# First projection unit in two parts, attention mask moved to VectorE, key gathers paced

## What was changed

The first unit runs k-tiles 0 to 3 of all five jobs and then 4 to 7 of all, in five banks. Its results are copied out of PSUM unscaled and scaled later in SBUF. All squares are ScalarE's, in four large instructions, and VectorE adds them in three halvings. The mask of the first attention is added by VectorE in the instruction that also takes the maximum (as a minimum of negated scores), and the exponential has a scale of -1. The gather of key page p waits for job 9 + p to be done, and the loads of two pooling matrices go in between.

```diff
@@ gpsimd
-            low_half_squares()
...
-            pages_of(0, "k", 0, 8, flat(kpage), s_k[0][0])
-            pages_of(0, "k", 8, 16, flat(kpage0), s_k[0][1])
+            for p in range(16):
+                pool.wait_ge(job_done, JOB0[U_V] - 1 + p)
+                if p in (6, 11):
+                    g = p // 5 + 1
+                    pool.wait_ge(pm_ps, g - 1)
+                    load(poolm[g % 2], ...)
+                keys = kpage[:, p:p + 1] if p < 8 else kpage0[:, p - 8:p - 7]
+                pages_of(0, "k", p, p + 1, flat(keys), s_k[0][p // 8])
@@ tensor
+            def first_unit():
+                pe.wait_ge(wlo_ready, 1)
+                for ks in (range(4), range(4, KT)):
+                    for J in range(JOB0[U_U + 1]):
+                        n, form, what, c0, w, i = JOBS[J]
+                        for k in ks:
+                            pe.wait_ge(h_ready, 2 * (k + 1))
+                            for m, (wt, act_) in enumerate(((whi_v[0], h_hi), (whi_v[0], h_lo), (wlo_v[0], h_hi))):
+                                last = pe.matmul(first_bank(J)[0:w, 0:256], act_[:, k, c0:c0 + w], wt[:, k, :],
+                                                 start=(k == 0 and m == 0), stop=(k == KT - 1 and m == 2))
+                        if ks[0]:
+                            last.then_inc(job_done, 1)
...
-                    if J == JOB0[U_U] + 3:
+                    if J == JOB0[U_U] + 7:
                         token_sums()
...
-                    for m in range(2):
-                        pe.matmul(pp[2 + i % 2][0:w, 512 * m:512 * m + 512], ident_r[0:w, 0:w], mask0r[j][0:w, :],
-                                  start=True, stop=False)
                     for m in range(2):
                         last = pe.matmul(pp[2 + i % 2][0:w, 512 * m:512 * m + 512], q0[64 * m:64 * m + 64, h, c0:c0 + w],
-                                         k0[64 * m:64 * m + 64, h, TS:N0], start=False, stop=True)
+                                         k0[64 * m:64 * m + 64, h, TS:N0], start=True, stop=True)
...
-            SUM_AT = (5, 1, 1)
+            SUM_AT = (8, 1, 1)
@@ vector
+            def unscaled(J):
+                n, form, what, c0, w, i = JOBS[J]
+                dve.wait_ge(job_done, J + 1)
+                dve.tensor_copy(u0[0:w, i, 0:256], first_bank(J)[0:w, 0:256]).then_inc(job_free, 1)
+            def scale_first():
+                for i, (_, w) in enumerate(TOK0):
+                    dve.tensor_scalar(u0[0:w, i, 0:256], u0[0:w, i, 0:256], rt[0][0:w, i:i + 1], None, ALU.mult)
...
-                    sv = pp[2 + u][0:w, :].rearrange("p (m n) -> p m n", m=2)
-                    dve.tensor_reduce(st[0:w, 2 * u:2 * u + 2], sv, AX.X, ALU.max, negate=True).then_inc(p0["m"], 1)
+                    for m in range(2):
+                        s_ = pp[2 + u][0:w, 512 * m:512 * m + 512]
+                        dve.tensor_tensor_reduce(out=s_, in0=s_, in1=masks0[j][0:w, :], scale=-1.0, scalar=-3 * NEG,
+                                                 op0=ALU.add, op1=ALU.min,
+                                                 accum_out=st[0:w, 2 * u + m:2 * u + m + 1]).then_inc(p0["m"], 1)
@@ scalar
+            def input_squares():
+                for i in range(2):
+                    for src, c0, w in half(0):
+                        act.activation(sq[0][:, 4 * i:4 * i + 4, c0:c0 + w], src[:, 4 * i:4 * i + 4, 0:w],
+                                       ACT.Square).then_inc(n_sq, 1)
...
-                    act.wait_ge(p0["m"], i + 1)
...
                     for m in range(2):
-                        last = act.activation(e_p[u][m][0:w, :], pp[2 + u][0:w, 512 * m:512 * m + 512], ACT.Exp,
+                        act.wait_ge(p0["m"], 2 * i + m + 1)
+                        last = act.activation(e_p[u][m][0:w, :], pp[2 + u][0:w, 512 * m:512 * m + 512], ACT.Exp, scale=-1.0,
```

More of the change, by code:

```diff
@@ L315, in build @@
         u0 = at("u0", W_QKV + 5968, 2560)[:, :].rearrange("p (i f) -> p i f", i=5)
-        mask0 = [at("mask00", W_T, 2 * SEQ, F32R), at("mask01", W_QKV + 5968, SEQ, F32R)]
-        mask0r = [mask0[0][:, 0:SEQ], mask0[0][:, SEQ:2 * SEQ], mask0[1][:, :]]
+        mask0 = [at("mask00", W_T, 2 * SEQ), at("mask01", W_QKV + 5968, SEQ)]
+        masks0 = [mask0[0][:, 0:SEQ], mask0[0][:, SEQ:2 * SEQ], mask0[1][:, :]]
         k1_at = (0, 4 * N1, 4 * N1 + 4 * NG)
@@ L391, in build @@
         n_sq, n_sum, n_v, n_root, n_r, n_hi, rt_ps = (sem(f"n_{n}") for n in ("sq", "sum", "v", "root", "r", "hi", "rt"))
-        n_low_half, n_total, r_sum, r_v, r_root = (sem(n) for n in ("n_low_half", "n_total", "r_sum", "r_v", "r_root"))
+        n_total, r_sum, r_v, r_root = (sem(n) for n in ("n_total", "r_sum", "r_v", "r_root"))
         up_relu, up_hi = sem("up_relu"), sem("up_hi")
@@ L433, in build, with first_bank @@
         SUMS = [0, 2 * KT, 3 * KT, 4 * KT]
-        SQUARES = [0, KT, 2 * KT]
-        TOTAL = [4, 0, 0]
+        SQUARES = [0, 4, 4 + KT]
+        TOTAL = [0, 0, 0]
+        def first_bank(J):
+            return bank[J if J < 4 else 7]
         def half(f):
@@ L519, in pages_of @@
                     cached(dst[:, p - p0_, :], kind, p, s)
[L521 to L530, removed]
             flat = lambda t: t.rearrange("p g t n -> p g (t n)")
@@ L547, in _ @@
             pool.wait_ge(row_ready, 1)
-            pages_of(0, "k", 0, 8, flat(kpage), s_k[0][0])
-            pages_of(0, "k", 8, 16, flat(kpage0), s_k[0][1])
+            for p in range(16):
[3 more added lines that the diff above has]
+                    pool.wait_ge(pm_ps, g - 1)
+                    load(poolm[g % 2], a["poolm"][:, 4 * N1 * g:4 * N1 * (g + 1)].rearrange("p (i n) -> p i n", i=4),
+                         s_pm[g % 2])
+                keys = kpage[:, p:p + 1] if p < 8 else kpage0[:, p - 8:p - 7]
+                pages_of(0, "k", p, p + 1, flat(keys), s_k[0][p // 8])
             pool.wait_ge(job_free, JOB0[U_K])
@@ L552, in _ @@
             store(a["o_v0"], v0[:, 4, :])
[L553 to L556, removed]
             pool.wait_ge(pm_ps, 3)
@@ L797, in scores @@
                         pe.wait_ge(m_ready, 2 * i + 2)
-                    if i == 2:
-                        pe.wait_ge(s_m0[1], 16)
-                    for m in range(2):
-                        pe.matmul(pp[2 + i % 2][0:w, 512 * m:512 * m + 512], ident_r[0:w, 0:w], mask0r[j][0:w, :],
-                                  start=True, stop=False)
                     for m in range(2):
                         last = pe.matmul(pp[2 + i % 2][0:w, 512 * m:512 * m + 512], q0[64 * m:64 * m + 64, h, c0:c0 + w],
-                                         k0[64 * m:64 * m + 64, h, TS:N0], start=False, stop=True)
+                                         k0[64 * m:64 * m + 64, h, TS:N0], start=True, stop=True)
                     last.then_inc(p0["s"], 1)
@@ L829, in product @@
                     last.then_inc(p0["pv"], 1)
-                pe.wait_ge(m0_ready, 1)
-                pe.wait_ge(s_m0[0], 16)
                 scores(0)
@@ L907, in prompt1 @@
                 pe.wait_ge(s_m1, 16)
+                pe.wait_ge(m0_ready, 1)
                 pe.wait_ge(qb_ready, 8)
@@ L955, in _ @@
             NORM_U = (U_U, U_M, U_K1, U_M1)
-            SUM_AT = (5, 1, 1)
+            SUM_AT = (8, 1, 1)
             NORM_START = {JOB0[n]: f for f, n in enumerate(NORM_U)}
-            dense(U_U, U_V + 1)
+            first_unit()
+            dense(U_U + 1, U_V + 1)
             pool_(0)
@@ L1107, in add_square @@
                 total = sq[f][:, TOTAL[f], 0:NORM_W[f]]
-                dve.wait_ge(n_sq, SQUARES[f] + (2 * (k - 3) if f == 0 else k + 1))
+                dve.wait_ge(n_sq, SQUARES[f] + k + 1)
                 ins = dve.tensor_tensor(total, total, sq[f][:, k, 0:NORM_W[f]], ALU.add)
-                if k == KT - 1 and f:
+                if k == KT - 1:
                     ins.then_inc(n_total, 1)
@@ L1113, in add_square, with input_squares @@
                     link(ins)
[L1115 to L1119, removed]
+            def input_squares(step):
+                if step == 2:
+                    dve.wait_ge(n_sq, 4)
+                n = 2 ** step
+                ins = dve.tensor_tensor(sq[0][:, 0:n, :], sq[0][:, 0:n, :], sq[0][:, n:2 * n, :], ALU.add)
+                if step:
+                    link(ins)
+                else:
+                    ins.then_inc(n_total, 1)
+            def unscaled(J):
[5 more added lines that the diff above has]
+                    dve.tensor_scalar(u0[0:w, i, 0:256], u0[0:w, i, 0:256], rt[0][0:w, i:i + 1], None, ALU.mult)
             def token_norm():
@@ L1310, in maximum @@
                     dve.wait_ge(p0["s"], i + 1)
-                    sv = pp[2 + u][0:w, :].rearrange("p (m n) -> p m n", m=2)
-                    dve.tensor_reduce(st[0:w, 2 * u:2 * u + 2], sv, AX.X, ALU.max, negate=True).then_inc(p0["m"], 1)
+                    if i in (0, 2):
+                        dve.wait_ge(s_m0[i // 2], 16)
```

(29 more changed lines are left out.)

## The computation

```python
# layer 0 of 2; prompt of 512 tokens, 8 samples of 8 tokens, D_MODEL 1024
h = rmsnorm(x, g)                       # x * rsqrt(mean(x*x) + eps) * g
proj = h @ w_in                         # u (512), q (512), k (512), v (512)
a_out = pool_mix(u, ...)                # causal means of 2, 4, 8, 16 tokens, then a 128x128 mix
logits = where(kpos <= qpos, q @ k.T / 8, -inf)   # 4 heads, 2 maps each
a = softmax(logits)[0] - lam * softmax(logits)[1]
o_b = rmsnorm(a @ v, subln_g) * 0.8     # the samples attend to 16 paged blocks of K and V as well
x = x + concat(a_out, o_b) @ w_out
x = x + square(relu(rmsnorm(x) @ w_up)) @ w_down
# layer 1: short convolution and dilated windows, then the same kind of MLP
```

## Where the time went without the edit

| what | value |
|---|---|
| time of the profiled execution | 803.33 us |
| span of core 0, the slowest | 801.5 us |
| spans of cores 0 to 3 | 801.5, 800.2, 799.4, 790.7 us |
| spans of cores 4 to 7 | 779.9, 787.0, 788.1, 777.4 us |
| busy share, TensorE / VectorE / ScalarE / GpSimd (core 0) | 92% / 60% / 40% / 9% |
| mean granted clock, die 0 / die 1 | 0.968 / 0.982 |
| mask matmuls of the first attention (24, core 0) | median 433 ns |
| score matmuls of the first attention (48, core 0) | median 650 ns |
| residual adds from PSUM, 128x332 (40, core 0) | mean 497 ns |

### Profiler output for the unedited kernel

The page is one execution under the profiler, slowest core; times in us unless marked ns, Lnnn a source line. Parts: engine busy times, 40 slices in busy tenths (PEclk is TensorE's granted clock), DMA queues, the critical chain, the costliest instruction groups (busy, mean ns, idle before and its releaser), DMA issues.

```text
span 801.5 us, 12528 instructions; the slowest of 8 cores (777.4 to 801.5 us)
## 1 busy us (share of the span) xinstructions
PE 738.1 (92%) x5401; PEld 687.4 (86%) x5401; DVE 479.1 (60%) x643; ACT 324.2 (40%) x418; POOL 72.5 (9%) x92
## 2 busy tenths in 40 slices
PE   0696999989998999999999998999999899999996
PEld 0696989645897999999999998999997578899996
DVE  1853233569568667456465465655565633499995
ACT  2531001356253444244243342433442333577773
POOL 2353010250000000000000001010000000000000
PEclk9997999989999999999999999999999879999999
DMA  8545153441043556456657944764675724599970
GB/s 216 205 152 164 53 191 116 150 134 31 2 158 120 174 202 214 157 193 210 212 181 239 274 158 139 238 244 166 239 258 181 227 102 158 162 331 340 345 267 27
DMA packets 23303, 146.91 MB, mean 183 GB/s; under 512 B 3103, under 2 KB 3151, under 8 KB 9616
## 3 DMA queue, kind: packets, MB, share of 16 engines
q1 hardware_dynamic: 15984, 111.98, 41.9%
q0 software_dynamic: 7264, 34.13, 13.5%
HBM read 142.94 MB, written 14.07 MB: 196 GB/s over the span
## 4 chain that ended last, share of the span: by engine, by line
PE 80%; DVE 10%; DMA 5%; ACT 2%; issue 2%; SPq 0%; DVEq 0%; ACTq 0%
PE pp L634 67%; DMA raw<-in_wts 3%; DVE wlo L1010 3%; DMA xr<-in_xb 2%; DVE h_lo L1100 2%; PE pp L903 2%; PE pp L888 2%; PE pp L827 1%; PE pp L804 1%; PE pp L711 1%; DVE v L1359 1%; PE pp L897 1%; ACT whi L1499 1%; PE pp L801 1%; PE pp L814 1%
## 5 line engine op out<-in xcount | busy, mean ns | idle before, releaser
L1010 DVE TENSOR_TENSOR wlo<-raw,whi 128x2048 fp32r<-128x2048 f32 x104 | 237.9, 2289 | 92.2 <-ACT whi L1499 91.0
L1499 ACT ACTIVATE whi<-raw 128x2048 fp32r<-128x2048 f32 x104 | 198.0, 1914 | 212.1 <-DMA raw<-in_wts 206.4
L634 PE MATMUL pp<-whi,h_hi 128*128 128x256 f32 (+1 forms) x528 | 153.2, 290 | 27.1 <-DVE h_lo L1100 26.4
L634 PE MATMUL pp<-wlo,h_hi 128*128 128x256 f32 (+1 forms) x528 | 150.2, 285 | 6.1 <-issue 6.1
L634 PE MATMUL pp<-whi,h_lo 128*128 128x256 f32 (+1 forms) x528 | 149.8, 284 | 0.7 <-issue 0.4
L634 PE MATMUL pp<-h_hi,whi 128*128 128x332 f32 (+2 forms) x448 | 140.1, 313 | 5.8 <-DVE h_lo L1100 5.6
L634 PE MATMUL pp<-h_lo,whi 128*128 128x332 f32 (+2 forms) x448 | 137.5, 307 | 0.0
L634 PE MATMUL pp<-h_hi,wlo 128*128 128x332 f32 (+2 forms) x448 | 137.4, 307 | 0.0
L634 PEld LDWEIGHTS pp<-whi,h_hi 128*128 128x128 f32 (+1 forms) x528 | 100.5, 190 | 30.2 <-issue 24.7
L634 PEld LDWEIGHTS pp<-wlo,h_hi 128*128 128x128 f32 (+1 forms) x528 | 100.7, 191 | 6.5 <-issue 6.5
L634 PEld LDWEIGHTS pp<-whi,h_lo 128*128 128x128 f32 (+1 forms) x528 | 100.9, 191 | 0.0
(11 more groups left out here) (259 smaller groups left out, 1153.8 us busy)
## 6 DMA issues: line engine op xcount, KB each, us to landing
raw<-in_wts SPq DMA_DIRECT2D x104, 1024.0 KB, 6.4
out_o_d<-in_d POOLq DMA_DIRECT2D x15, 544.0 KB, 6.4
vpage<-in_cache_v POOLq DMA_DIRECT2D x1, 3328.0 KB, 24.0
poolm<-in_poolm POOLq DMA_DIRECT2D x4, 664.0 KB, 7.0
kpage<-in_cache_k POOLq DMA_DIRECT2D x1, 2048.0 KB, 16.9
out_o_d<-in_d POOLq DMA_DIRECT2D x4, 504.0 KB, 5.2
x<-in_xa SPq DMA_DIRECT2D x2, 664.0 KB, 14.0
kpage<-in_cache_k POOLq DMA_DIRECT2D x1, 1280.0 KB, 11.8
```

What stands on the lines that cost most here:

```text
L634: last = pe.matmul(out, l, r, start=(k == 0 and m == 0), stop=(k == KT - 1 and m == 2))
L1010: dve.tensor_tensor(wlo_v[slot_of(n)], kw(raw[slot_of(n)]), whi_v[n % NW].bitcast(F32), ALU.subtract).then_inc(wlo_ready, 1)
L1499: act.activation(whi[n % NW][:, :], raw[slot_of(n)][:, :], ACT.Copy).then_inc(whi_ready, 1)
```

## A guess before measuring

TensorE (busy 92%) was taken to bound the span, so only shortening its work or filling its idle time counts. First unit, gathers and first attention: 805.4 - 6.5 - 8 - 1 = 790 us, range 780 to 800.

## Timing with the edit

Change in run time: -2.7%.

The kernel after takes 784.06 us (median of 5, 783.52 to 785.34). The ratio to before is 0.9734, 95% interval 0.9691 to 0.9777, or 21.4 us of 805.4. Of five executions of the kernel before, four took 802.8 to 809.1 us and one 884.1.

A forecast was written before the change was run, and what follows sets the result against it.

The forecast's parts named there:

- First unit: First unit's matmuls: no GpSimd squares and k 0 to 3 of all jobs first end it near 38.5 us, 6.5 us earlier.
- Gathers: 60 to 72 us, core 0's die: back-to-back gathers idle TensorE, a 10 us loss; spacing them recovers 8 us.
- First attention: 172 to 203 us: mask moves from TensorE to VectorE, the limit passes to VectorE, 1 us gained.
- The way to the slower side: Fused add and minimum costs twice the estimate, stall moves with the gathers: about 812 us; slower by over 1%, chance 0.04.

## Review

### Why the prediction was right

**The outcome and its main cause.** The kernel went from 805.4 to 784.1 us (ratio 0.973). The main cause is that the 16 key gathers no longer go out in a burst. With the pacing put alone into the old kernel it took 791.6 us, 12 to 13 us less than the old kernel beside it (ratio 0.985, interval 0.981 to 0.988). With the burst put back into the new kernel it took 792.7 us (791.6 without its longest execution), 7.5 to 8.6 more than the new kernel, and TensorE again stood idle for 7.4 and 8.5 us on two cores, with no wait in the profile but "issue". The new first unit gives most of the rest: with pacing and mask but the old first unit the kernel took 791.7 us, 7.6 more than the new kernel.

**First unit, forecast 6.5 us: held.** The forecast was that TensorE would start near 20.5 us, some 3 us sooner, and fill its waits with the other four jobs, so that the unit would end near 38.5 us instead of 45.1. It started at 20.6 and ended at 36.8, before the sums, which were part of the 45.1 and now come later. From the input's arrival to the first pooling product, cores without a stall take 48.1 to 49.5 us after against 55.4 to 55.9 before, which is 6.7 us (means 48.9 and 55.6). Part of the reason is visible in the first residuals. VectorE's timeline of the old kernel and, in a block behind it, GpSimd's (start us, us):

```profile
19.46 2.20 DVE L1100 SCALAR_TENSOR_TENSOR h_lo<-x,gains,h_hi 128x332 fp32r<-128x332 f32 x1 [5.10 <-ACT h_hi L1552]
21.59 1.58 DVE L1100 SCALAR_TENSOR_TENSOR h_lo<-xr,gains,h_hi 128x188 fp32r<-128x188 f32 x1
23.10 2.70 DVE L1100 SCALAR_TENSOR_TENSOR h_lo<-x,gains,h_hi 128x332 fp32r<-128x332 f32 x1
```

```profile
18.91 2.40 POOL L525 TENSOR_TENSOR sq<-x 128x1328 f32<-128x1328 f32 x1 [13.22 <-DMA xr<-in_xb]
21.27 1.69 POOL L525 TENSOR_TENSOR sq<-xr 128x752 f32<-128x752 f32 x1
23.04 2.40 POOL L528 TENSOR_TENSOR sq<-sq 128x1040 f32<-128x1040 f32 x1
```

and VectorE's of the new kernel, core 2:

```profile
19.55 0.56 DVE L1104 SCALAR_TENSOR_TENSOR h_lo<-x,gains,h_hi 128x332 fp32r<-128x332 f32 x1 [5.86 <-ACT h_hi L1587]
20.03 0.41 DVE L1104 SCALAR_TENSOR_TENSOR h_lo<-xr,gains,h_hi 128x188 fp32r<-128x188 f32 x1
20.36 0.56 DVE L1104 SCALAR_TENSOR_TENSOR h_lo<-x,gains,h_hi 128x332 fp32r<-128x332 f32 x1
```

Each residual lasted about as long as the GpSimd instruction beside it (2.20 by 2.40, 1.58 by 1.69), and 0.56 and 0.41 us with GpSimd silent. The Trainium skill, page "SBUF — State Buffer", section "Who interferes with whom", says that a VectorE instruction with two SBUF inputs contends with a GpSimd instruction that reads SBUF, one holding the shared ports while the other waits. By that rule, the trace agrees: these residuals have two such inputs, and the first three end 0.2 to 0.4 us behind the GpSimd instruction beside them. How much of the 6.7 us is due to the silent GpSimd and how much to the new order of the k-tiles, no run separates.

**Gathers, forecast 8 us recovered of a loss of 10: right in mechanism, too small in size.** The forecast was that TensorE's idle time with no wait but "issue" came from GpSimd's back-to-back gathers and would go when they were spread. In the old kernel, between the input's arrival and the first pooling product, the cores of die 0 took 66.2 to 68.5 us and those of die 1 55.4 to 55.9: the loss was 10.6 to 12.9 us (mean 11.7), with the low clock behind it. Paced gathers recovered all of it (no idle time "issue" on any core); I had left 2 us for a burst that still stalls, and there was none. This term was 3.7 us too small, the largest part of the error of the forecast, 784 against 790.

**First attention, forecast 1 us: right that the limit passes to VectorE, undersized in its own stage and not to be seen at the end.** The masked minimum takes 0.71 us, and the estimate was 0.69; but its working does not give that, as 497 ns for 332 columns come to 0.77 us for 512 in proportion, so the closeness is partly luck. The second of two starts 0.60 us behind the first. The stage from the last pooling product to the head sums shortened by 2 us (58.1 to 56.1, mean of eight cores; 57.8 with the mask put back on TensorE). In the time of the whole kernel these 2 us are not visible: with pacing alone it took 791.6 us, with pacing and mask 791.7; with the mask back on TensorE the two shortest of four executions took 783.0 and 783.2. So the 1 us that the forecast counted at the end is not shown there.

**The sum.** 6.7 + 11.7 + 2.0 gives 20.4 us, or 18.4 without the 2.0 that no time of the whole kernel shows, beside a measured 21.4 (ratio 0.9734, interval 0.9691 to 0.9777); the forecast sum was 15.5. The way to the slower side, that the minimum costs twice the estimate and that the stall moves along with the gathers, did not happen in either half. Its time was given as about 812 us, but its own terms, 805.4 - 6.5 + 12 x 1.4, come to 815.7.

**What the sum hid.** The parts do not add up in any order. The first unit alone in the old kernel gained nothing (805.5 against 804.5 us, ratio 0.998): cores of die 1 had their 7 us, but cores 2 and 3 stalled for 14.3 and 16.5 us in the burst, and the slowest core sets the time. With paced gathers it brings 7.6 us (791.7 to 784.1). But first unit and mask together, still with the burst, took 792.7 us, although the mask acts only after 120 us: there the same burst stalled cores 2 and 3 for 1.2 and 8.5 us in the traced execution. So the pacing is worth 12 to 13 us as the first part and 7.5 to 8.6 as the last, and the division of the rest among the parts depends on how long the burst happens to stall, which no run explains.

### What to carry to other kernels

When one engine shows idle time with no releaser, on some cores only, look at what another engine sends to DMA in that stretch, and compare the dies before pricing anything: the excess of the stalled cores over the others is the price. Try spreading gathers by address list over the jobs that run beside them: in this kernel a burst of plain loads of the same bytes was harmless and the burst of gathers was not. A gain made elsewhere can be hidden by such a stall until it is gone. If two engines are both nearly full, as TensorE and VectorE were in the attention, work moved from one to the other brings little of its size: shedding some 8.3 us of mask matmuls (12 pairs, estimated at 0.69 us) shortened the stage by 2.

### What was not expected of the hardware

- The stall differs from core to core and from kernel to kernel. With the same 16 gathers in a burst, the new first unit's cores of die 0 took between 49.3 and 70.1 us from the input's arrival to the first pooling product, about 49 us being a core without a stall, and cores 4 to 7 lost nothing in the trace of any of the three kernels with that burst.
- A burst of 16 plain loads of 256 KB, issued in 8.5 us and moved at up to 291 GB/s, did not hold TensorE up; a burst of 16 gathers of the same size, issued one in 1.25 us and moved at 188 GB/s, did. What held up TensorE's instructions is not shown by these records, nor why on die 0 alone. The traces speak against a late fetch of its instructions: on core 0 of the old kernel the stall lasts from 60.8 to 71.1 us, and the profile's DMA view has no packet of an instruction queue between 55 and 76 us, so the stall ended without one.
- Between its stalls TensorE issued one or two matmuls at a time, up to 3.9 us apart, and the granted clock then fell to its lower level (0.50 between 60 and 72 us on core 3 with the first unit alone, where TensorE was busy for 1.12 of the 12 us), which adds to the price of the idle time.
